# Two first blocks of a network on one core: the first norm's gain applied after the turn, and the first eight experts numbered early

**Profile.** One profiled execution on the slowest core, in us unless ns is written; L12 is line 12 of the kernel. 1 busy time (PEld: TensorE's weight loads), 2 busy tenths in 40 slices (PEclk: granted clock), 3 DMA queues, 4 the chain that ended last, 5 costly groups with the idle time before them and its releaser, 6 DMA issues.

```text
span 2706.6 us, 29540 instructions
## 1 busy us (share of the span) xinstructions
PE 2513.9 (93%) x10053; PEld 1584.0 (59%) x10053; DVE 1761.8 (65%) x3962; ACT 996.6 (37%) x2038; POOL 666.8 (25%) x636
## 2 busy tenths in 40 slices
PE   8989998899998999988987899999999999999999
PEld 4544444365544665443432357885788668865787
DVE  2678876656767667768777576654665556637654
ACT  1236322234323364223222245433544444424543
POOL 0144443333554334434444120001000110002000
PEclk9999999899999999989999999999999999999999
DMA  7699999999999999999999724543254405523452
GB/s 299 253 410 416 418 416 421 413 422 421 397 421 421 421 409 386 422 419 421 421 421 420 314 115 171 186 164 132 100 196 143 185 32 217 186 107 123 162 193 95
DMA packets 111488, 791.03 MB, mean 292 GB/s; under 512 B 12995, under 2 KB 15702, under 8 KB 20358
## 3 DMA queue, kind: packets, MB, share of 16 engines
q0 software_dynamic: 74464, 540.07, 48.5%
q1 hardware_dynamic: 36902, 249.44, 24.3%
HBM read 788.39 MB, written 4.22 MB: 293 GB/s over the span
## 4 chain that ended last, share of the span: by engine, by line
PE 65%; DMA 17%; DVE 12%; ACT 3%; issue 2%; POOL 1%; SPq 0%; DVEq 0%; ACTq 0%; POOLq 0%
PE psum L1520 16%; PE psum L1637 13%; PE psum L1199 10%; DMA arena<-in_peer_uv,scratch 9%; PE psum L1594 8%; DMA weights<-in_peer_uv,scratch 7%; PE psum L1596 4%; DVE arena L2482 2%; DVE weights L2482 2%; PE psum L1305 2%; PE psum L1313 1%; PE psum L1176 1%; PE psum L1291 1%; PE psum L1398 1%; PE psum L1280 1%
## 5 line engine op out<-in xcount | busy, mean ns | idle before, releaser
L1520 PE MATMUL psum<-weights,scratch 128*128 128x512 f32 x1024 | 487.2, 624 | 76.8 <-ACT scratch L1975 76.4
L1520 PE MATMUL psum<-arena,scratch 128*128 128x512 f32 x1024 | 477.6, 612 | 56.3 <-ACT scratch L1975 55.9
L2855 DVE TENSOR_TENSOR piece<-weights,piece 128x2048 fp32r<-128x2048 f32 x128 | 292.1, 2292 | 181.7 <-ACT piece L2068 181.7
L2482 DVE SCALAR_TENSOR_TENSOR arena<-arena,x 128x1024 f32<-128x1024 f32 x256 | 310.3, 1224 | 152.9 <-DMA arena<-in_peer_uv,scratch 151.2
L3009 POOL DMA_INDIRECT weights<-in_peer_uv,scratch x256 | 290.1, 1133 | 451.5 <-PE psum L1520 399.4
L2482 DVE SCALAR_TENSOR_TENSOR weights<-weights,x 128x1024 f32<-128x1024 f32 x256 | 310.1, 1226 | 138.6 <-DMA weights<-in_peer_uv,scratch 135.7
L3009 POOL DMA_INDIRECT arena<-in_peer_uv,scratch x256 | 294.2, 1149 | 390.0 <-PE psum L1520 374.0
L1520 PEld LDWEIGHTS psum<-weights,scratch 128*128 128x128 f32 x1024 | 196.6, 199 | 324.2 <-issue 226.6
L1520 PEld LDWEIGHTS psum<-arena,scratch 128*128 128x128 f32 x1024 | 193.2, 195 | 298.8 <-issue 203.6
L1969 ACT ACTIVATE scratch<-scratch 128x2 f32<-128x2 f32 x255 | 51.9, 203 | 845.3 <-DVE arena L2482 426.9
L1637 PE MATMUL psum<-piece,hidden 128*128 128x512 f32 x1536 | 358.9, 390 | 0.0
(11 more groups left out here) (284 smaller groups left out, 2832.5 us busy)
## 6 DMA issues: line engine op xcount, KB each, us to landing
weights<-in_w_up SPq DMA_DIRECT2D x64, 1024.0 KB, 4.8
weights<-in_w_down SPq DMA_DIRECT2D x64, 1024.0 KB, 4.8
weights<-in_w_kv_b SPq DMA_DIRECT2D x16, 1024.0 KB, 9.4
weights<-in_a_w_in SPq DMA_DIRECT2D x5, 2048.0 KB, 12.3
weights<-in_peer_w_q SPq DMA_DIRECT2D x8, 1024.0 KB, 9.2
weights<-in_w_q_b SPq DMA_DIRECT2D x8, 1024.0 KB, 9.4
weights<-in_a_w_out SPq DMA_DIRECT2D x4, 2048.0 KB, 8.4
weights<-in_w_qkv_a SPq DMA_DIRECT2D x3, 2048.0 KB, 16.6
```

The lines of the kernel that those rows point to most:

```text
L1520: mm = pe.matmul(psum[g.bank][:, :], diagonal[:, n % DIAGONALS, :], row[:, D + half * BANK:D + (half + 1) * BANK], start=(k == 0), stop=(k ...
L2482: dve.scalar_tensor_tensor(u, u, 1.0, x[:, n // SEL % NT, :], ALU.mult, ALU.mult, accum_out=dots[:, n % SEL:n % SEL + 1]).then_inc(dotted. ...
L2855: dve.tensor_tensor(split_piece[n][1][:, :], raw_piece[n], split_piece[n][0][:, :], ALU.subtract)\
```

**Timings so far.**

| what | us |
|---|---|
| median of 3 runs (lowest, highest) | 2707.79 (2707.36, 2708.39) |
| span of the profiled execution | 2706.6 |
| TensorE busy | 2513.9 (93%) |
| VectorE busy | 1761.8 (65%) |
| ScalarE busy | 996.6 (37%) |
| GpSimd busy | 666.8 (25%) |
| chain that ended last: TensorE, DMA, VectorE | 65%, 17%, 12% of the span |

**Task.**

```python
x = _layer_norm(ALPHA * x + mix, ln_g[layer, 0], ln_b[layer, 0])   # (x - mean) * rstd * g + b
# PEER: 8 heads, 128 keys of each half, 16 best of each, 16 best of the 256 pairs
q = (xt @ w_pq).reshape(T, 8, 2, 64)
scores = einsum('thcd,hckd->thck', q, sub_keys)
s_top, i_top = lax.top_k(scores, 16)
cand = s_top[:, :, 0, :, None] + s_top[:, :, 1, None, :]
cand_ids = i_top[:, :, 0, :, None] * 128 + i_top[:, :, 1, None, :]
g_s, g_i = lax.top_k(cand.reshape(T, 8, 256), 16)
expert_ids = take_along_axis(cand_ids.reshape(T, 8, 256), g_i)
gates = softmax(g_s)
h = gelu(einsum('td,ted->te', x, u[expert_ids]))
out = einsum('te,ted->td', gates * h, v[expert_ids])
```

**Modification.** The norm's gain and bias rows are loaded with the other gain rows and turned with them, so that they lie by column. The turn of x starts after its scaling by mean and deviation alone; ScalarE applies gain and bias while it copies the first half of the turned x, VectorE the second half, and x itself gets its gain and bias on VectorE afterwards. The queries of head 0 start on the first half of the turned copy. `later_blocks[3]` is cut in two: four of its eight steps stay ahead of the queries, the other four come after `later_blocks[4]`; its rotation moves to two steps of the later loop. The load of the second chunk of query weights is queued behind the piece of `w_o_a` that waits for the normed x. For head 0, the first eight of the sixteen best pairs are numbered before the search for the second eight, and GpSimd waits for them alone before the first gather.

```diff
-            load_chunks(peer_chunks)
+            load_chunks(peer_chunks[0:1])
             load_ln_rows()
             sp.wait_ge(x_ready, 1)
             load_kept(0, A["w_o_a"][0], 2)
+            load_chunks(peer_chunks[1:2])
...
+            def project_part(block, ks):
+
+                c, c0, _, w, t, g = block
+                if ks[0] == 0:
+                    bank_free(g)
+                for k in ks:
+                    mm = pe.matmul(psum[g.bank][:, 0:w], xT[:, k, t * P:(t + 1) * P], c.columns(k, c0, w), start=(k == 0), stop=(k == KB - 1))
+                if ks[-1] == KB - 1:
+                    mm.then_inc(psum_filled[g.bank], 1)
...
             def first_queries():
 
-                pe.wait_ge(*ln_done[0, 0])
+                pe.wait_ge(x_scaled, 1)
                 turns(peer_turn)
-                copied(peer_turn.last)
                 for h in range(2):
-                    queries_of(peer_chunks[0], peer_q[h], (h,))
+                    queries_of(peer_chunks[0], peer_q[h], (h,), None if h else peer_turn.done)
...
-                project([later_blocks[n] for n in (4, 5, 1)])
+                project([later_blocks[4]])
+                project_part(later_blocks[3], range(KB // 2, KB))
+                project([later_blocks[n] for n in (5, 1)])
...
-            project([later_blocks[3]])
+            project_part(later_blocks[3], range(KB // 2))
             first_queries()
...
                 root(ln_root[0, 0], 1)
-                outputs([later_blocks[3]], to_y)
-                turns(peer_turn)
+                _, dst, g = peer_turn.groups[0]
+                filled(g)
+                for j in range(4):
+                    last = act.activation(dst[:, j, :], psum[g.bank][:, j * P:(j + 1) * P], ACT.Identity,
+                                          bias=gainT[:, FIRST_B + j:FIRST_B + j + 1], scale=gainT[:, FIRST_G + j:FIRST_G + j + 1])
+                last.then_inc(psum_freed[g.bank], 1)
...
-                then(dve.tensor_scalar(x[:, t, :], x[:, t, :], mean_var[:, t, 0:1], rstd[:, 0:1], ALU.subtract, ALU.mult))
+                scaled = dve.tensor_scalar(x[:, t, :], x[:, t, :], mean_var[:, t, 0:1], rstd[:, 0:1], ALU.subtract, ALU.mult)
+                if (k, t) == (0, 0):
+                    scaled.then_inc(x_scaled, 1)
+                    dve.wait_ge(x_scaled, 1)
+                    copied(gain_turn.last)
+                    _, dst, g = peer_turn.groups[1]
+                    filled(g)
+                    for j in range(4):
+                        gain, bias = (gainT[:, at + 4 + j:at + 5 + j] for at in (FIRST_G, FIRST_B))
+                        last = dve.tensor_scalar(dst[:, j, :], psum[g.bank][:, j * P:(j + 1) * P], gain, bias, ALU.mult, ALU.add)
+                    last.then_inc(psum_freed[g.bank], 1)
+                else:
+                    then(scaled)
...
                 pairs = [(candidates, best_v[:, best], best_i[:, best])]
                 best_eight(pairs, 0)
+                early = TOPK // 2 if (w, h) == (0, 0) else 0
+                if early:
+                    numbered(0, early, TOPK * TOPK).then_inc(first_routed, 1)
+                    dve.wait_ge(first_routed, 1)
                 taken(pairs)
                 best_eight(pairs, 8)
...
-                    if k % TOPK == 0:
+                    if n == 0:
+                        pool.wait_ge(first_routed, 1)
+                    elif k % TOPK == 0 or n == TOPK // 2:
                         pool.wait_ge(routed.sem, w * PEER_HEADS + h + 1)
```

More of the change, by code:

```diff
@@ L69 @@
 RMS_EPS_2 = 1e-6
-GAIN_ROWS = 2 * 4 * KB + Q_RANK // P + KV_RANK // P
+FIRST_G = 2 * 4 * KB + Q_RANK // P + KV_RANK // P
+FIRST_B = FIRST_G + KB
+GAIN_ROWS = FIRST_B + KB
 MASKED = -1e30
@@ L100 @@
 SECOND_COPY, SECOND_TURN, SECOND_O_TURN = 5, 7, 34
-SECOND_ROPES = ((1, 1, 0), (2, 1, 1), (6, 0, 0), (7, 0, 1))
+SECOND_ROPES = ((1, 1, 0), (2, 1, 1), (3, 3, 0), (4, 3, 1), (6, 0, 0), (7, 0, 1))
 SECOND_AT = (9, 11, 13, 15, 17, 19, 21, 23)
@@ L406, in build @@
         x_ready = sem("x_ready")
+        x_scaled = sem("x_scaled")
+        first_routed = sem("first_routed")
         in_ready = Counter(sem("in_ready"))
@@ L1094, in _ @@
             gain_at = 0
-            for src, rows in ((A["norm_mix"], 4 * KB), (A["norm_mlp"], 4 * KB), (A["c_q_a_gain"], 2), (A["c_kv_a_gain"], 1)):
+            for src, rows in ((A["norm_mix"], 4 * KB), (A["norm_mlp"], 4 * KB), (A["c_q_a_gain"], 2), (A["c_kv_a_gain"], 1),
+                              (A["ln_g"][0:1, 0], KB), (A["ln_b"][0:1, 0], KB)):
                 sp.dma_start(norm_gains[gain_at:gain_at + rows, :],
@@ L1201, in project, with queries_of @@
                     mm.then_inc(psum_filled[g.bank], 1)
-            def queries_of(c, g, heads):
+            def queries_of(c, g, heads, turned=None):
                 pe.wait_ge(c.sem, c.loaded)
@@ L1207, in queries_of @@
                     for k in range(KB):
+                        if turned and j == 0 and k % 4 == 0:
+                            copied(turned[k // 4])
                         mm = pe.matmul(psum[g.bank][:, j * P:(j + 1) * P], c.columns(k, h % 4 * P, P),
@@ L1769, in _ @@
             project([later_blocks[2]])
-            pe.wait_ge(bias_read, 16 * 6)
+            pe.wait_ge(bias_read, 16 * 8)
             turns(gain_turn)
@@ L1999, in first_queries @@
                 gate(0, 0)
-                outputs([later_blocks[n] for n in (4, 5)], to_y)
+                outputs([later_blocks[n] for n in (4, 3)], to_y)
                 gate(0, 1)
-                outputs([later_blocks[1]], to_y)
+                outputs([later_blocks[n] for n in (5, 1)], to_y)
             def sines():
@@ L2435, in taken, with numbered @@
                     need(last)
+                def numbered(first, n, at):
+                    some = slice(h * TOPK + first, h * TOPK + first + n)
+                    for c, (op, amount) in enumerate(((ALU.logical_shift_right, 4), (ALU.bitwise_and, 15))):
+                        last = mark(dve.tensor_single_scalar(part_i[:, c * n:(c + 1) * n], best_i[:, some], amount, op))
+                    need(last)
+                    then(dve.tensor_copy(part_f[:, 0:2 * n], part_i[:, 0:2 * n]))
+                    room = match[:, at:at + 2 * n * TOPK]
+                    rows, m = room.rearrange("p (r a) -> p r a", a=TOPK), room.rearrange("p (c r a) -> p c r a", c=2, a=TOPK)
+                    then(dve.tensor_tensor(rows, each(part_f[:, 0:2 * n], TOPK), over(const_at("iota"), 2 * n), ALU.is_equal))
+                    then(dve.tensor_tensor(m, m, ids.unsqueeze(2).broadcast_to([P, 2, n, TOPK]), ALU.mult))
+                    then(dve.tensor_reduce(numbers[:, 0:2 * n], rows, AX.X, ALU.add))
+                    return dve.scalar_tensor_tensor(expert[:, t, some], numbers[:, 0:n], float(PEER_KEYS), numbers[:, n:2 * n],
+                                                    ALU.mult, ALU.add)
                 keys = [(s[c], tops[:, h, c, :], places[:, h, c, :]) for c in range(2)]
@@ L2455, in route @@
                 yield
[L2456 to L2467, removed]
+                numbered(early, TOPK - early, TOPK * TOPK if early else 0).then_inc(routed.sem, 1)
                 dve.wait_ge(routed.sem, w * PEER_HEADS + h + 1)
@@ L2619, in second_step @@
                     if pair == at:
-                        block, heads = later_blocks[1] if n == 1 else s.block, SLOT_COLS // HD // 2
+                        block, heads = later_blocks[n] if n in later_blocks else s.block, SLOT_COLS // HD // 2
                         last = (at, n, half) == SECOND_ROPES[-1]
@@ L2661, in experts @@
                 whole(layer_norm(0, 0))
-                rope(later_blocks[3])
                 whole(route(0, 0))
@@ L2786, in angles @@
                 half = ROPE // 2
-                dve.wait_ge(bias_read, 16 * 6)
+                dve.wait_ge(bias_read, 16 * 8)
                 dve.tensor_tensor(small_at("c_k_gain")[:, 0:NOPE], small_at("c_k_gain")[:, 0:NOPE], small_at("c_q_gain")[:, 0:NOPE], ALU.mult)
```

**After the run.** Change in run time: +0.18%.

The changed kernel took 2714.20 us (median of 14 runs, 2708.99 to 2716.51), the kernel before 2708.12 us (14 runs, 2706.24 to 2712.26). The ratio of the two is 1.0018 with a 95% interval of 1.0010 to 1.0025, which is 4.9 us slower (2.7 to 6.8); the two medians by themselves lie 6.1 us apart. This text goes by the ratio. The forecast was 2709.5 us, between 2703.5 and 2714.0. The profiled execution spans 2712.5 us instead of 2706.6.

The account below looks back on a forecast made before the run. The prediction took the DMA engines, full at 418 GB/s from the first gathers on, to bound the kernel. A late load of 5.0 us less a 2.7 us earlier start made 2.3 us slower; it expected 2709.5 us, between 2703.5 and 2714.0.

Parts of the forecast that it names:

- The load's price: Second 2048 KB of query weights, loaded after the first gathers instead of before: 5.0 us at 418 GB/s.
- The start: First gather of the stream: 2.7 us sooner, 2.6 from early numbering and 0.1 from the early turn of x.
- strongest rival: Gather queue runs empty while TensorE is late: 3.4 us add to the 2.3, giving 2713.5 us; no separate chance.
- early turn of x: Before head 0's queries: x ready some 3 us sooner, but TensorE waits for weights landing at 103.07; 0.1 us gained.
- numbering eight experts ahead of the rest: Before the first gather: numbering half of sixteen lets it issue at about 114.4, 2.6 us sooner.
- the forecast's other rival: Query weights land well before x is ready: start gains nearly 3 us more, about 2707 us; no separate chance.

Follow-up runs that it names:

- the two with one eighth of the second chunk: Only 256 of 2048 KB of the second query-weight load kept: in the changed kernel 2710.49 us, ratio 1.0006; in the kernel before 2708.10 us, ratio 0.9999.

**Why the prediction was right about the mechanism and short on its size.**

The change costs 4.9 us (2.7 to 6.8), chiefly because it moves a 2048 KB load of query weights into the gather stream, the stage in which one indirect DMA per pick fetches the looked-up rows. From 120 to about 1500 us the DMA engines are full (share 1.00 to 1.02), and a load added there takes their time: an estimated 5.0 us for 2048 KB at the measured 418 GB/s. Before, that load had landed by 111.4 us, and the engines' share was 0.07 and less between 112 and 118 us, ahead of the stream. In the kernel before, delaying this load alone until 121.5 us gave 2713.15 us, ratio 1.0017 (1.0008 to 1.0026), the same as the whole change at 1.0018 (1.0010 to 1.0025), with TensorE's order untouched. That the late load alone is enough for the whole loss is thus shown. That TensorE's own delay would have cost nothing is not.

- The forecast was: the stream starts 2.7 us sooner, the late load costs 5.0, net 2.3 slower, drawn down to 1.7 (2709.5 against 2707.79). The load's price was right: moved alone it cost 4.6 us (2.2 to 7.0). The start was the term that was mis-sized: it came 0.65 us sooner, not 2.7. 5.0 less 0.65 is 4.35 us, close to the 4.9 measured and to the 4.59 us by which the last gather was late. The times can't tell 4.35 from 5.0, so what those 0.65 us brought is not shown.
- As a time, 2714.20 us lies 0.2 above the forecast's upper end of 2714.0; as a difference, 4.9 us is inside the 6.2 that this end allowed over 2707.79. The number of the strongest rival, 2713.5, was nearer than the forecast's 2709.5; whether its mechanism was, the time alone does not say.
- That the early turn of x gives little, because the query weights land only at 103, was right in the profiled execution: TensorE had x turned by 99.5 us and waited 3.96 us for the weights, which landed at 103.4. But this landing time is not fixed: in three executions of other variants the same load landed at 96.8 to 97.8 us, with the same copy beside it.
- What the forecast missed is what that idle time costs. Before, TensorE idled 1.04 us ahead of the queries at the full clock. Now it idled 3.96 us, the granted clock read 0.50 (the 1.2 GHz level) at 104 to 106 us, and the 32 query matmuls took 5.38 us instead of 3.81, 1.57 us more. With 0.26 us of later start that makes routing, the search for each token's experts, begin 1.83 us later (109.83 instead of 108.00); numbering eight experts ahead of the rest then gained 2.48 us, against 2.6 forecast, and 0.65 were left.
- The Trainium skill, "TensorE: Matmul & The Clock Gate", Part 1, says that the half-rate clock is the default and that activity lifts it to 2.4 GHz; the trace agrees, with 0.50 granted behind the wait and 1.00 again from 108 us.
- The strongest rival was that the delay on TensorE drains the queue and adds 3.4 us to the late load. TensorE was 6.3 us late at the first weighted row (138.34 instead of 132.06), and the gathers of slots 4 to 7 issued 6.2 us late. In the traces this and the load do not add up: the last gather was 4.6 us late with both, 4.8 with the late load alone, and 6.3 with TensorE late and seven eighths of the load left out. In the changed kernel the late load filled the time that the delayed gathers left: the DMA share stays at 0.99 to 1.02 from 118 to 140 us. With seven eighths of the load left out the share fell to 0.92 and 0.89, and the time was 2710.49 us, ratio 1.0006 (0.9997 to 1.0015). So the late TensorE alone costs between nothing and 4 us by the times, and how much stays open. The profiled execution of that kernel, 2714.96 us and the slowest of its eleven, lost as much as the changed kernel, with the weights landing as late as there (103.5): in such an execution TensorE's delay alone was enough. The intervals of the times by themselves do not exclude a sum.
- Why the weights came so late is shown too. A copy of 3072 KB, issued 1.7 us ahead of them, shares the DMA engines. With that copy held back until the weights had landed, they took 7.5 us instead of 15.9, the queries 3.81 us at the full clock, and the kernel 2709.87 us, ratio 1.0006 (0.9997 to 1.0015), 4.3 us less than the median of the changed kernel. The second load was issued as far behind the first gather there (3.8 us), but the stream began 4.7 us sooner than in the kernel before; TensorE's delay was smaller as well (2.2 us at gather 4), and the run does not part the two. It also brings about the forecast's other rival, weights that land well before x is ready, for which about 2707 us was given: the ratio gives 1.6 us slower than before, where this rival meant 0.8 faster, and the interval just reaches that.
- The Trainium skill, "DMA: Bandwidth & Descriptors", Queues, rings and completion order, says that each DMA engine takes turns between the queues that have work for it, packet by packet; 15.9 us beside the copy and 7.5 us without it agree.
- With all eight steps of `later_blocks[3]` ahead of the queries again, and the rest of the change kept, the kernel took 2707.44 us, ratio 0.9997 (0.9988 to 1.0006). The slowdown comes from cutting that block, since the cut holds back the load that goes to the place of its weights, and takes work from in front of the queries, where TensorE then idles.
- The early numbering alone put the first gather 2.87 us sooner and the time at 1.0000 (0.9991 to 1.0009) of before. A gain of up to 2.4 us is not excluded; none is shown. The last gather was 2.06 us sooner in the profiled execution, but that one was 2.5 us faster than its kernel's median.

**What to carry to other kernels.**

Where one stage keeps the DMA engines full, ask of every load whether it lies ahead of that stage or inside it: moved inside, it takes the DMA engines' time there (4.6 us measured for 2048 KB, when this load alone was moved). Before work is pulled ahead of a matmul, look at when all its operands land, the weights too; the wait that comes second takes the gain, and work taken from in front of it becomes idle time, as the 3.96 us did here. A cut that lets one engine start sooner also moves the moment when the buffer it reads from is free, and with it the load that waits for that buffer.

**What the runs showed of the hardware.**

- A TensorE wait of 3.96 us cost more than its length: the granted clock was 0.50 behind it and the next 32 matmuls took 5.38 us instead of 3.81. With waits of 1.04 us (before) and 1.25 us (copy held back, and block 3 whole) ahead of the same matmuls, the clock stayed at 1.00 and they took 3.81.
- The landing time of the same 2048 KB load beside the 3072 KB copy was not steady. It took 15.3 to 16.0 us in four profiled executions (before, changed, and the two with one eighth of the second chunk) and 9.3 to 10.0 in three (block 3 whole, second chunk late, early numbering alone), though nothing was changed ahead of it. The two groups differ in when the copy was issued: 1.68 to 1.95 us ahead of the load in the four, 0.5 to 0.6 us ahead in the three. That this head start is the reason is argued from seven executions; no run set it on its own. The changed kernel's runs spread over 7.5 us (2708.99 to 2716.51); that this load is the reason is a guess, since only one of those runs was profiled.
